# A fused mixer and feed-forward kernel on eight cores: chunk rounds, feed-forward steps and final norm put in another order

### What does this kernel compute?

```python
h = adaln(x, g_norm_mix, shift_m, scale_m)              # rms norm, scale, shift
gate_b, gate_c, h_conv, q, k, v, z, a, bt = split(h @ w_in)
ya = grouped_rms(gate_b * conv3(gate_c * h_conv))
q, k, v = split(silu(conv4(concat(q, k, v))))           # q, k l2-normalized per head
o = chunked_gated_delta_rule(q, k, v, g(a), sigmoid(bt))  # a scan over the sequence:
#   v_new = u - w @ state; o_c = q_dec @ state + attn @ v_new
#   state = state * exp(g_last) + k_dec.T @ v_new
o = rms_norm(o, g_dn_out) * silu(z)
x = x + gate_m * (concat(ya, o) @ w_out)
h = adaln(x, g_norm_ffn, shift_f, scale_f)
x = x + gate_f * ((silu(h @ w_gate) * (h @ w_up)) @ w_down)
out = adaln(x, g_norm_final, shift_o, scale_o)
```

### What does the change do?

- `Sbf`, the bfloat16 copy of the state, exists twice and alternates by chunk; `st_s` stands ahead of `st_o`.
- In own blocks the chunk rounds get a `gap` in each empty place, and two more ahead of them.
- A feed-forward hidden tile is two steps (`ffn_g`, `ffn_u`) of 8 matmuls, and a down group is four steps, one for each row tile.
- The final norm of a row tile is split in `final` (square on ScalarE, root on GpSimd) and `final_x` (scale on VectorE, shift on GpSimd, store), and both stand in the second half of the down part, one row tile behind its matmuls. Its square is written to `sl`, not to `xsb`.
- The scalars (`scal0`) stand first in the preparation of a block, `conv_v` comes after the convolutions of k and q, and the squares of k and q (`ksq`) are steps of their own behind the next convolution.
- The transposes of the next norm are woven with the decay steps in the blocks ahead, the last reduction of `ada` is three steps behind its matmuls, and in own blocks four steps of the projections stand behind the transposes of the second norm.

```diff
-Sbf = carve(256, BF)
+Sbf = [carve(256, BF) for _ in range(2)]
...
-    seq += [("st_p", b), ("st_v", b)] + ([("st_o", b)] if full(b) else []) + [("st_s", b)]
+    seq += [("st_p", b), ("st_v", b), ("st_s", b)] + ([("st_o", b)] if full(b) else [])
     out = [("gap",)] * 5 + [("lane", b, i) for i in range(4)] + [("lane_out", b), ("gap",), ("gap",), ("lane_T", b)]
-    out += [("gap",)] * 4
+    out += [("gap",)] * (6 if full(b) else 4)
     for slot in range(len(seq) + skew * 3):
         for c in range(NT):
             i = slot - skew * c
             if 0 <= i < len(seq):
                 s = seq[i]
                 out.append((s[0], s[1], c) + s[2:])
+            elif full(b):
+                out.append(("gap",))
     return out
 
 def prep_steps(b):
 
-    out = [("conv_k", b, 1, h) for h in range(4)]
-    out += [("conv_v", b, c) for c in range(NT)]
-    if full(b):
-        out += [("conv_k", b, 0, h) for h in range(4)]
+    out = [("scal0", b)]
+    for t in ((1, 0) if full(b) else (1,)):
+        for h in range(4):
+            out += [("conv_k", b, t, h)] + ([("ksq", b, t, h - 1)] if h else [])
+        out += [("ksq", b, t, 3)]
     k = [("k_tok", b, c) for c in range(NT)]
-    out += [("sumsq", b), ("scal0", b), k[0], k[1], ("scal1", b), k[2], ("scal2", b), k[3]]
+    v_ = [("conv_v", b, c) for c in range(NT)]
+    out += [("scal1", b), v_[0], ("sumsq", b), v_[1], k[0], ("scal2", b), v_[2], k[1], v_[3], k[2], k[3]]
     dec = [("rows", b)]
...
 def ffn_steps(b):
-    out = [("ffn_up", b, J) for J in range(NHC)]
-    return out + [("ffn_down", b, hf, G) for hf in range(2) for G in range(3)]
+    out = [(s, b, J) for J in range(NHC) for s in ("ffn_g", "ffn_u")]
+    out += [("ffn_down", b, 0, G, tt) for G in range(3) for tt in range(NT)]
+    for tt in range(NT):
+        out += [("ffn_down", b, 1, 0, tt)] + ([("final", b, tt - 1)] if tt else []) + [("ffn_down", b, 1, 1, tt)]
+        out += ([("final_x", b, tt - 1)] if tt else []) + [("ffn_down", b, 1, 2, tt)]
+    return out + [("final", b, 3)]
 
 def order():
     yield ("setup",)
-    yield from weave([("ada_load", 0), ("ada_load", 1)] + [s for j in range(4) for s in (("ada", j), ("ada_load", j + 2))][:-1], norm_steps(0, 0)[0])
+    yield from weave([("ada_load", 0), ("ada_load", 1)] + [s for j in range(4) for s in (("ada", j), ("ada_x", j), ("ada_load", j + 2))][:-1], norm_steps(0, 0)[0])
     yield ("mod_pp", 0)
     yield from norm_steps(0, 0)[1]
     late = []
@@ -422,8 +430,11 @@
             if NADA - 1 in ada_of[b]:
                 extra.insert(2 * len(ada_of[b]), ("mod_pp", 1))
             rest = proj_rest(b) if b == LP else []
-            A = weave(proj_kv(b) + rest + prep, extra, casts, nxt_n) + nxt_T + dec
-            yield from weave(A, late) if late else A
+            A = weave(proj_kv(b) + rest + prep, extra, casts, nxt_n + [("gap",)]) + weave(nxt_T, dec)
+            A = weave(A, late) if late else A
+            for j in ada_of[b]:
+                A.insert(A.index(("ada", j)) + 3, ("ada_x", j))
+            yield from A
             late = chunk_steps(b, 3)
             continue
         first = b == nblk_pre
@@ -439,14 +450,14 @@
         n2, n2T = norm_steps(p, 1)
         yield from op[:2] + [n2[0], op[2], n2[1], n2[4], op[3], n2[2], n2[5], n2[3], n2[6]]
         rest = proj_rest(b)
-        yield from weave(rest[:2] + [n2[7]] + rest[2:] + n2T, prep + dec)
-        yield from weave(ffn_steps(p), chunk_steps(b, 3), [("gap",)] * 3 + nxt_n + [("gap",)] * 2 + nxt_T)
-        late = [("final", p, tt) for tt in range(NT)]
+        yield from weave(rest[:2] + [n2[7]] + rest[2:-4] + n2T + rest[-4:], prep + dec)
+        yield from weave(ffn_steps(p), chunk_steps(b, 3), [("gap",)] * 2 + nxt_n + [("gap",)] + nxt_T + [("gap",)] * 4)
+        late = [("final_x", p, 3)]
     p = NB - 1
     ld, op = out_steps(p)
     yield from ld + [("o_T", p, c) for c in range(NT)] + late + op
     n2, n2T = norm_steps(p, 1)
-    yield from n2 + n2T + ffn_steps(p) + [("final", p, tt) for tt in range(NT)]
+    yield from n2 + n2T + ffn_steps(p) + [("final_x", p, 3)]
 
...
-            mm = pe.matmul(hs(t, h), lhsT=kT[set_of(b)][:, h, c * P:(c + 1) * P], rhs=Sbf[:, h, :],
+            mm = pe.matmul(hs(t, h), lhsT=kT[set_of(b)][:, h, c * P:(c + 1) * P], rhs=Sbf[c % 2][:, h, :],
...
-    def ffn_down(b, hf, G):
+    def ffn_down(b, hf, G, tt):
         n = min(8, NHC - G * 8)
-        pe.wait_ge(*fa_dve.at(b, G * 8 + n - 1))
-        pe.wait_ge(*rin(("d", b, hf, G)))
-        for tt in range(NT):
-            if G == 0:
-                take("d", ("fd", b, hf, tt), x2_dve.at(b, hf, tt))
-            for j in range(n):
-                J = G * 8 + j
-                mm = pe.matmul(psk(("fd", b, hf, tt))[:], lhsT=actT[:, J, tt * P:(tt + 1) * P],
-                               rhs=rtile(("d", b, hf, G))[:, j, :], start=(J == 0), stop=(J == NHC - 1))
-            mm.then_inc(*fd_mm.tick(b, hf, G, tt))
+        if tt == 0:
+            pe.wait_ge(*fa_dve.at(b, G * 8 + n - 1))
+            pe.wait_ge(*rin(("d", b, hf, G)))
+        if G == 0:
+            take("d", ("fd", b, hf, tt), x2_dve.at(b, hf, tt))
+        for j in range(n):
+            J = G * 8 + j
+            mm = pe.matmul(psk(("fd", b, hf, tt))[:], lhsT=actT[:, J, tt * P:(tt + 1) * P],
+                           rhs=rtile(("d", b, hf, G))[:, j, :], start=(J == 0), stop=(J == NHC - 1))
+        mm.then_inc(*fd_mm.tick(b, hf, G, tt))
...
-                sp.wait_ge(*fd_mm.at(b - 1, 1, 2, 3))
+                sp.wait_ge(*fin_act.at(b - 1, 3))
...
-    def ffn_down(b, hf, G):
-        weights(("d", b, hf, G))
-
-    def final(b, tt):
+    def ffn_down(b, hf, G, tt):
+        if tt == (3 if hf and G else 0):
+            weights(("d", b, hf, G))
+
...
         pool.wait_ge(*fr_pool.at(b, tt, 0))
         root(r, 1, fr_pool.tick(b, tt))
+
+    def final_x(b, tt):
         pool.wait_ge(*fin_dve.at(b, tt))
         pool.tensor_tensor(out=X[:, tt, :], in0=X[:, tt, :], in1=sh_o, op=ALU.add).then_inc(*fin_pool.tick(b, tt))
...
-    def conv_k(b, t, h):
+    def ksq(b, t, h):
...
-        if f and b > nblk_pre:
-            act.wait_ge(*fin_act.at(b - 1, tt))
...
-        act.activation(out=Sbf, in_=S32, func=AF.Copy).then_inc(*Sb_act.tick(b, c))
+        act.activation(out=Sbf[(c + 1) % 2], in_=S32, func=AF.Copy).then_inc(*Sb_act.tick(b, c))
         if b == LP and c == 3:
             act.wait_ge(*S_dve.at("masked"))
-            act.activation(out=Sbf, in_=S32, func=AF.Copy).then_inc(*Sb_act.tick("masked"))
+            act.activation(out=Sbf[0], in_=S32, func=AF.Copy).then_inc(*Sb_act.tick("masked"))
 
...
     def final(b, tt):
         act.wait_ge(*x2_dve.at(b, 1, tt))
-        act.wait_ge(*xT_mm.at(*(norm_before(b + 1, 1) if b + 1 < NB else (b, 1)), 3))
-        act.activation(out=xsb[:, tt, :], in_=X[:, tt, :], func=AF.Square, accum_out=st[:, 2, tt:tt + 1]
+        if tt > 1:
+            act.wait_ge(*fin_act.at(b, tt - 2))
+        act.activation(out=sl[:, tt % 2, :].bitcast(BF), in_=X[:, tt, :], func=AF.Square, accum_out=st[:, 2, tt:tt + 1]
                        ).then_inc(*fin_act.tick(b, tt))
```

More of the change, by code:

```diff
@@ L168, in emit @@
         sh_o, gs_o = modbc[:, 0, :], modbc[:, 1, :]
-        arena = sb("arena", [P, 28992])
+        arena = sb("arena", [P, 29248])
         aoff = [0]
@@ L203, in emit @@
         S32, Sd = carve(512), carve(512)
-        Sbf = carve(256, BF)
+        Sbf = [carve(256, BF) for _ in range(2)]
         osq = Erow
         tmp = Erow
-        assert aoff[0] <= 28992, aoff[0]
+        assert aoff[0] <= 29248, aoff[0]
         def xtile(f, tt):
@@ L702, in st_o @@
                 for h in range(4):
-                    pe.matmul(hs(t, h), lhsT=qT[:, h, c * P:(c + 1) * P], rhs=Sbf[:, h, :], start=True, stop=False)
+                    pe.matmul(hs(t, h), lhsT=qT[:, h, c * P:(c + 1) * P], rhs=Sbf[c % 2][:, h, :], start=True, stop=False)
                     mm = pe.matmul(hs(t, h), lhsT=c4(attn, c)[:, h, :], rhs=c4(vnew, c % 2)[:, h, :], start=False, stop=True)
@@ L770, in out_proj, with ffn_g @@
                     mm.then_inc(*op_mm.tick(b, tt, hf))
-            def ffn_up(b, J):
+            def ffn_g(b, J):
                 g, j = J // 4, J % 4
@@ L779, in ffn_up, with ffn_u @@
                 project(t, rtile(("g", b, g)), j, h2T).then_inc(*fg_mm.tick(b, J))
+            def ffn_u(b, J):
+                g, j = J // 4, J % 4
                 if j == 0:
@@ L801, in pe_program @@
                   "st_s": st_s, "proj_h": proj_h, "proj_c": proj_c, "conv_m": conv_m, "gate_b": gate_b, "z_gate": z_gate,
-                  "o_T": o_T, "out_proj": out_proj, "ffn_up": ffn_up, "ffn_down": ffn_down}
+                  "o_T": o_T, "out_proj": out_proj, "ffn_g": ffn_g, "ffn_u": ffn_u, "ffn_down": ffn_down}
             for step, *at in steps:
@@ L950, in sync_program @@
                   "lane_out": lane_store, "lane_T": lane_T_, "proj": proj, "proj_h": proj_h,
```

(25 more changed lines are left out.)

### What did one profiled run look like?

The page is one execution under the profiler, slowest core; times in us unless marked ns, Lnnn a source line. Parts: engine busy times, 40 slices in busy tenths (PEclk is TensorE's granted clock), DMA queues, the critical chain, the costliest instruction groups (busy, mean ns, idle before and its releaser), DMA issues.

```text
span 2935.8 us, 49361 instructions; the slowest of 8 cores (2901.9 to 2935.8 us)
## 1 busy us (share of the span) xinstructions
PE 2418.5 (82%) x15863; PEld 1310.1 (45%) x16104; DVE 1300.9 (44%) x2595; ACT 870.7 (30%) x1501; POOL 565.4 (19%) x803
## 2 busy tenths in 40 slices
PE   4778767765785789988998998899899889989796
PEld 1444444434553444444444444444444444444343
DVE  1246666565656344334434433443443344344321
ACT  0322233322343332242233224223322422332220
POOL 3012443222212111120121112012111201211201
PEclk9889888877897899999999999999999999999898
DMA  7744467644332324434452543445244344524343
GB/s 183 171 117 128 105 152 195 154 115 115 122 91 65 101 86 150 142 120 135 122 172 75 157 140 125 136 125 171 89 146 142 119 136 132 163 83 132 135 128 108
DMA packets 361172, 380.30 MB, mean 130 GB/s; under 512 B 80944, under 2 KB 314672, under 8 KB 360928
## 3 DMA queue, kind: packets, MB, share of 16 engines
q1 hardware_dynamic: 350688, 355.78, 38.8%
q0 software_dynamic: 10240, 21.35, 5.3%
HBM read 364.35 MB, written 52.95 MB: 142 GB/s over the span
## 4 chain that ended last, share of the span: by engine, by line
PE 58%; DVE 13%; issue 10%; DMA 8%; ACT 4%; SPq 4%; POOL 2%; DVEq 1%; ACTq 0%; POOLq 0%
PE ps L524 25%; PE ps L794 9%; PE ps L530 3%; PE ps L768 2%; PE ps L503 2%; PE ps L565 2%; SPq L914 2%; PE ps L576 2%; DMA arena<-lane_dr 2%; DMA arena<-w_ada 1%; PE ps L654 1%; PE ps L672 1%; PE ps L513 1%; PE ps L651 1%; DMA arena<-b_bc 1%
## 5 line engine op out<-in xcount | busy, mean ns | idle before, releaser
L524 PE MATMUL ps<-arena,ring 128*128 128x512 bf16 x2739 | 641.6, 390 | 35.9 <-DVE arena L1216 27.2
L524 PE MATMUL ps<-h1T,ring 128*128 128x512 bf16 (+1 forms) x1821 | 412.8, 378 | 39.4 <-DMA ring<-win_bf 20.6
L524 PEld LDWEIGHTS ps<-arena,ring 128*128 128x128 bf16 x2816 | 277.1, 100 | 360.7 <-issue 70.7
L794 PE MATMUL ps<-ring,arena 128*128 128x512 bf16 x1370 | 307.7, 379 | 2.1
L524 PEld LDWEIGHTS ps<-h1T,ring 128*128 128x128 bf16 x1888 | 181.3, 100 | 237.7 <-issue 50.3
L1513 DVE TENSOR_TENSOR arena<-ps,arena 128x512 bf16<-128x512 f32 x176 | 121.5, 691 | 366.2 <-PE ps L524 334.2
L1714 ACT ACTIVATE arena<-ps 128x512 f32<-128x512 f32 x176 | 105.0, 596 | 402.2 <-PE ps L524 378.2
L794 PEld LDWEIGHTS ps<-ring,arena 128*128 128x128 bf16 x1408 | 135.3, 98 | 157.2 <-issue 0.2
L964 POOL TENSOR_TENSOR st<-st,prm 128x1 f32<-128x1 f32 (+2 forms) x192 | 158.3, 824 | 28.7 <-POOL st L1089 0.6
L1656 ACT ACTIVATE arena<-ps 128x512 bf16<-128x512 f32 x128 | 76.3, 596 | 268.3 <-PE ps L672 267.9
L768 PE MATMUL ps<-ring,arena 128*128 128x512 bf16 x502 | 122.8, 402 | 36.2 <-DVE arena L1507 31.9
(11 more groups left out here) (200 smaller groups left out, 3632.8 us busy)
## 6 DMA issues: line engine op xcount, KB each, us to landing
ring<-wgu_bf SPq DMA_DIRECT2D x80, 1024.0 KB, 6.2
ring<-win_bf SPq DMA_DIRECT2D x59, 1024.0 KB, 6.6
ring<-wdn_bf SPq DMA_DIRECT2D x32, 1024.0 KB, 6.7
xin<-x_own SPq DMA_DIRECT2D x48, 512.0 KB, 6.2
ring<-w_ada SPq DMA_DIRECT2D x10, 2048.0 KB, 9.6
xin<-x_pre SPq DMA_DIRECT2D x32, 512.0 KB, 5.2
ring<-wout_bf SPq DMA_DIRECT2D x16, 1024.0 KB, 5.7
out<-arena SPq DMA_DIRECT2D x32, 512.0 KB, 3.1
```

Source lines behind the costliest of these rows:

```text
L524: mm = pe.matmul(t[:, 0:n], lhsT=wt[:, kc, j * P:(j + 1) * P], rhs=hT[:, kc, c0:TB], start=(kc == 0), stop=(kc == 7))
L794: mm = pe.matmul(psk(("fd", b, hf, tt))[:], lhsT=actT[:, J, tt * P:(tt + 1) * P], rhs=rtile(("d", b, hf, G))[:, j, :], start=(J == 0), sto ...
```

### How fast was the old version?

| | before |
|---|---|
| median of three runs | 2934.92 us |
| profiled execution, its own time | 2937.25 us |
| its span (core 6, the slowest) | 2935.8 us |
| spans of the eight cores | 2901.9 to 2935.8 us |
| busy PE / PEld / DVE / ACT / POOL | 82% / 45% / 44% / 30% / 19% |
| chain that ended last, by engine | PE 58%, DVE 13%, issue 10%, DMA 8% |

### What happened to the run time?

Change in run time: -3.0%.

The changed kernel takes 2845.65 us (median of four runs), the kernel before 2933.89 us: a ratio of 0.9696, 95% interval 0.9652 to 0.9739, or 88 us less.

A forecast was written before the change was run, and what follows sets the result against it. TensorE was taken to bound the own blocks, busy about nine tenths of the time. Gains of 14 (end), 75 (own blocks) and 20 us (blocks ahead), less 30 us of new waits, gave 79 us: about 2855 us, range 2795 to 2920.

The forecast's parts named there:

- The tail: End of the kernel, behind the last matmuls: with three of four row tiles normed earlier, about 14 of about 19 us go.
- The out-projection behind the final norm: Own blocks: the output projection waits 31.9 us for VectorE, held in the final norm; 25 us were taken off.
- The round trip of the inverses: Own blocks: merges wait 26.7 us for the 16 x 16 pieces; more matmuls ahead of them take 18 us off.
- The copy of the state: Own blocks: state steps wait 21.1 us for the state's copy; spreading them more widely takes 12 us off.
- The transposed input of the feed-forward part: Own blocks: the feed-forward part waits 23.5 us for its transposed input; 12 us were taken off.
- the scalars: Own blocks: the scalars hold the rows 12.3 us; 8 us were taken off.
- The blocks ahead: Blocks ahead of the own blocks: transposes wait 42.2 us for normed rows and now come later; 20 us off.
- New waits: Down part: in-order VectorE waits for GpSimd's root, with chunk steps behind it; 30 us set against the gain.
- The rival: Each block: in-order waits delay chunk rounds, the recurrence falls behind TensorE, only the end's gain stays; 2945 us, no separate chance.

### Why was the prediction right in its total and wrong in its parts?

The prediction was 2855 us, and 2845.65 us was measured against 2933.89 us before. Below, "the cycles" are the seven own blocks' periods from the first transposed mixer output to the last, 1766 us before and 1707 us after; the stretch ahead of them went from 979 to 969 us, and the part behind them from 176 to 148 us (medians of the eight cores). The main cause of the gain is that PE stopped waiting in the own blocks: over the seven cycles its idle time fell from 155 to 96 us (mean of the six cores with nearly all matmul records), while its busy time stayed at 1611 us. The largest single contributor found is the place of the state step. With it put behind the output step again, and nothing else changed, the kernel took 2888 us (ratio to the kernel before 0.9833 against 0.9696), and PE waited 78 us for the copy of the state; that is 40 of the 88 us. The preparation of a block in its new order is worth 18 us (2865 us without it). The other parts taken back one at a time make no clear difference (gaps of the chunk rounds, 4 us; final norm, none) or a gain (the fine steps, that is hidden tiles in two steps of 8 matmuls and down groups by row tile, 38 us the wrong way). These add up to some 24 of the 88 us, so most of the gain is not assigned to one edit: the wait for the inverses (31 us less) came back in no run that took back one part, and the edit ahead of the feed-forward part (its wait of 22 us is gone) was not run alone.

Point by point:

- **The tail, 14 us off.** Right: three of four row tiles are normed under matmuls, and the time from the last add to the end went from 21.6 to 10.0 us, 12 us off.
- **The out-projection behind the final norm, 25 us off.** The waits did go, 17.8 us in the seven cycles and 14.1 us in the last block. But this step failed as a gain: with the final norm put back behind the down part the kernel took 2846.5 us, no more than with it moved. The part behind the last mixer output gains 27 us from the move, 12 in its tail and most of the rest from the removed wait, with the clock in the 20 us behind the last mixer output at 0.93 instead of 0.68; the seven cycles lose 31 us to it. PE's idle time there is nearly the same (96 against 100 us), but its busy time is 1611 instead of 1575 us.
- **The round trip of the inverses, 18 us off, by the spread rounds.** The wait went from 32.2 to 1.3 us, more than forecast. The cause given was not shown: with the gaps taken out again the cycles grew by only 3 us and this wait stayed away. Which edit removed it stays open; the state part put alone into the kernel before did not (28.3 us against 25.9 us on core 0).
- **The copy of the state, 12 us off, "now spread more widely".** Here the reason was wrong. The spread did nothing for it; the state step ahead of the output step did. With the old order and all the spreading the wait was 78 us, more than twice the 35 us of the kernel before. In the old order the state step and the next chunk's use of the state stand in the same round, and the new order puts a round between them; why the wait is longer in the spread list was not shown. This is the most undersized term: 12 us against 40 measured (23 when the state part was put alone into the kernel before).
- **The transposed input of the feed-forward part, 12 us, and the scalars, 8 us.** Both waits are gone from the list of the slowest core (22.0 and 12.3 us). With the preparation alone put back the scalars' wait returned at 26.0 us and the kernel slowed by 18 us. The edit to the feed-forward input (four projection steps behind the transposes) was not run alone.
- **The blocks ahead, 20 us off.** Failed as sized. The wait of 42.2 us for the normed rows went (0.7 us are left), but the stretch ahead of the cycles is 10 us shorter at most, within the spread between cores, and the last state step of the blocks ahead ends where it did: its copy of the masked state starts at 891 us in both kernels (medians of the eight cores). Waits for VectorE in the chunk steps took the place of the old ones (between 200 and some 815 us, 23 us in the value step of the chunks, which were 3.3 us before). VectorE is busy for 61% of that stretch. A removed wait of PE brought up the next one.
- **New waits, 30 us against the gain.** Undersized. The waits that are new in the cycles add up to some 66 us on the slowest core (21.1, 17.7, 12.2, 9.0 and 6.0 us), and the prediction put its 30 us down to the final norm in the down part alone, where several edits take part. The two largest are 39 us for VectorE in the value step and the merges. They fell to 9 us with the feed-forward steps joined (2808 us in all), to 25 us with the final norm put back, and to nothing with the state step behind the output step. Not all of that came back as time, since other waits took their place: with the steps joined PE's idle time fell by 10 us.
- **The clock was left out.** It was a small gain in the last block (some 4 us of PE's busy time) and a loss in the cycles, where PE spent 94 us at 1.2 GHz in stretches of 8 us or more, and none before. With the final norm put back these were 22 us and the busy time 36 us less; with the feed-forward steps joined they were 59 us and the busy time 27 us less.

So the total came out within 10 us, which is luck: a term that was too small (the state) and one that was too large (the blocks ahead) were joined by two that cancelled (final norm) and by the fine steps, which cost more than they brought. The rival, in which VectorE's in-order waits eat the whole gain, did not happen, though VectorE's waits for GpSimd are in the trace. With the coarse steps the change brings 128 us (ratio 0.9564), so the fine steps took about 30% of that back.

### What carries over to other kernels?

In a recurrence that shares engines with other work, put the step that carries the state to the next chunk ahead of everything that only reads it, and pay with a second copy if that is what allows it; spreading the rounds did not replace this. A list cut finer is not better by itself, so time the size of the steps alone. And take a moved piece of work stage by stage: one total that does not move can hide a gain and a loss of 30 us each. In each stage read PE's busy and idle time apart, on cores with all of their matmul records: the loss of 31 us from the moved final norm was busy time at a lower clock, with hardly a change in the waits.

### What did the runs show of the hardware?

- TensorE's clock does not follow the sum of its idle time alone. On one core two kernels with 102 and 104 us of idle time in some 1700 us had clocks of 0.96 and 0.99, and 34 us of busy time lay between them. What decides it was not isolated. The place is known: behind two waits of 2.0 and 1.1 us in the decay steps the clock was 0.50 for some 16 us in the changed kernel, in the kernel before it fell at this place too but came back within 8 us (0.64 and 0.50 in two slices of 4 us, then 1.00), and with the final norm put back it was 1.00 behind waits of 2.0 and 1.5 us (core 1 of each, in a cycle in the middle).
- A table load of ScalarE takes 1283 ns, and the next instruction began 0.02 us behind it (1746.91 + 1.28 to 1748.21), as did a load behind the instruction ahead of it. The Trainium skill ("ScalarE: Activation LUTs", "What ACT_TABLE_LOAD costs") states about 1283 ns for the load, with which this trace agrees, and a drain of about 1380 ns with every switch. No such gap stands between these instructions, and the wait of PE at the first SiLU of each feed-forward part is 1.3 us (9.0 us in 7), the load alone; the measurement decides.
- 76 more table loads, some 92 us more of ScalarE, came with an order that made the kernel 18 us faster: at 34% busy, ScalarE had room for them.
